# Softmax sums of two attentions: reciprocal on VectorE in place of Ln and Exp on ScalarE

### What does this kernel compute?

```python
# first attention (neighbourhood, 8 heads), no sink
p = softmax_f32(jnp.concatenate([nb_logits, ctx_logits], axis=-1))
out = einsum(p_nb, v_blk) + einsum(p_ctx, cv)
# second attention (band of 384 keys, 8 heads), one sink logit per head
p = softmax_f32(jnp.concatenate([band_logits, ctx_logits, sink_col], axis=-1))
out = einsum(p_band, v_band) + einsum(p_ctx, cv)      # the sink has no value row
```

### What was edited?

VectorE no longer copies both banks in one instruction. In the first attention it copies bank 4 and writes the reciprocal of bank 5, and then signals `o_ev`. In the second it adds exp(sink) to bank 5 on the way to `osb`, copies bank 4, signals `o_ev`, and takes the reciprocal in place. ScalarE's Ln and Exp are gone; it keeps the Exp of the sinks at the first unit. GpSimd multiplies by `osb` in place of `rstd`.

```diff
--- before.py
+++ after.py
@@ -396,7 +396,7 @@
         sq_full, sq_free, sq_add = sem("sq_full"), sem("sq_free"), sem("sq_add")
         rs_exp, tm_full, h_done, fin_norm = sem("rs_exp"), sem("tm_full"), sem("h_done"), sem("fin_norm")
         s_full, l_full, p_full, p_free = sem("s_full"), sem("l_full"), sem("p_full"), sem("p_free")
-        o_full, o_ev, o_ln, o_rec, y_done = [sem(n) for n in ("o_full", "o_ev", "o_ln", "o_rec", "y_done")]
+        o_full, o_ev, o_sum, o_rec, y_done = [sem(n) for n in ("o_full", "o_ev", "o_sum", "o_rec", "y_done")]
         r_dve, r_mul, r_done = sem("r_dve"), sem("r_mul"), sem("r_done")
         m_done, m_sg = sem("m_done"), sem("m_sg")
 
@@ -885,14 +885,6 @@
                     n = s.unit
                     if n == 0:
                         e.activation(es[:], sinks, AF.Exp).then_inc(a_es, 1)
-                        e.wait_ge(a_es, 1)
-                    if n >= 2:
-                        e.wait_ge(y_done, n - 1)
-                    e.wait_ge(o_ev, n + 1)
-                    add = 0.0 if s.br == 0 else es[:, s.c:s.c + 1]
-                    e.activation(rstd[:, n % 2, :], osb[:, n % 2, 1, :], AF.Ln, bias=add, scale=1.0).then_inc(o_ln, 1)
-                    e.wait_ge(o_ln, n + 1)
-                    e.activation(rstd[:, n % 2, :], rstd[:, n % 2, :], AF.Exp, scale=-1.0).then_inc(o_rec, 1)
                 elif what == "mg":
                     dc, t = p[1:]
                     n = dc * NT + t
@@ -1045,13 +1037,22 @@
                     e.scalar_tensor_tensor(l_tile(s), s_banks(s), 0.125, table, ALU.mult, ALU.add).then_inc(l_full, 1)
                 elif what == "PV" and p[1].final:
                     s = p[1]
-                    n = s.unit
+                    n, first_sink = s.unit, 4 * NT
                     if n == 0:
                         e.wait_ge(d_spill[4], 16)
                     if n >= 2:
                         e.wait_ge(y_done, n - 1)
                     e.wait_ge(o_full, n + 1)
-                    e.tensor_copy(osb[:, n % 2], ps[:, 4:6, :]).then_inc(o_ev, 1)
+                    if n == first_sink:
+                        e.wait_ge(a_es, 1)
+                    if s.br == 0:
+                        e.tensor_copy(osb[:, n % 2, 0, :], banks[4])
+                        e.reciprocal(osb[:, n % 2, 1, :], banks[5]).then_inc(o_ev, 1)
+                    else:
+                        e.tensor_scalar(osb[:, n % 2, 1, :], banks[5], es[:, s.c:s.c + 1], None, ALU.add).then_inc(o_sum, 1)
+                        e.tensor_copy(osb[:, n % 2, 0, :], banks[4]).then_inc(o_ev, 1)
+                        e.wait_ge(o_sum, n - first_sink + 1)
+                        e.reciprocal(osb[:, n % 2, 1, :], osb[:, n % 2, 1, :]).then_inc(o_rec, 1)
                 elif what == "mg":
                     dc, t = p[1:]
                     n = dc * NT + t
@@ -1153,9 +1154,10 @@
                 elif what == "div":
                     s = p[1]
                     n = s.unit
-                    e.wait_ge(o_rec, n + 1)
                     e.wait_ge(o_ev, n + 1)
-                    dst, o, r = yT[:, 4 * s.br + s.c, tsl(s.t)], osb[:, n % 2, 0, :], rstd[:, n % 2, :]
+                    if s.br == 1:
+                        e.wait_ge(o_rec, n - 4 * NT + 1)
+                    dst, o, r = yT[:, 4 * s.br + s.c, tsl(s.t)], osb[:, n % 2, 0, :], osb[:, n % 2, 1, :]
                     if s.br == 0 and s.t < 4:
                         dst = dst.rearrange("p (r c b) -> p r b c", r=8, b=4)
                         o, r = [a.rearrange("p (r b c) -> p r b c", r=8, b=4) for a in (o, r)]
```

### Where does the old version spend its time?

One profiled execution on the slowest core, in us unless ns is written; L12 is line 12 of the kernel. 1 busy time (PEld: TensorE's weight loads), 2 busy tenths in 40 slices (PEclk: granted clock), 3 DMA queues, 4 the chain that ended last, 5 costly groups with the idle time before them and its releaser, 6 DMA issues.

```text
span 1911.4 us, 30959 instructions; the slowest of 8 cores (1906.9 to 1911.4 us)
## 1 busy us (share of the span) xinstructions
PE 1796.7 (94%) x10123; PEld 816.5 (43%) x10123; DVE 1206.8 (63%) x1710; ACT 643.1 (34%) x943; POOL 244.5 (13%) x249
## 2 busy tenths in 40 slices
PE   2799999999999998998888999999999999999996
PEld 1344444444444344444333444444444444444442
DVE  1387666666667935666775344457776666666688
ACT  2562111111114655674886222245511111111144
POOL 1000000000003200225452000023100000000043
PEclk9899999999999999999999999999999999999998
DMA  9943323333111543532223211071031111111114
GB/s 182 226 100 56 69 42 69 65 56 56 34 34 79 144 100 70 93 82 59 65 67 83 56 34 34 6 193 45 1 67 23 34 20 26 34 34 34 34 45 176
DMA packets 21784, 130.28 MB, mean 68 GB/s; under 512 B 2560, under 2 KB 3968, under 8 KB 12672
## 3 DMA queue, kind: packets, MB, share of 16 engines
q0 software_dynamic: 12672, 74.63, 22.7%
q1 hardware_dynamic: 8960, 53.68, 8.0%
HBM read 178.67 MB, written 23.59 MB: 106 GB/s over the span
## 4 chain that ended last, share of the span: by engine, by line
PE 82%; DVE 4%; issue 4%; DMA 4%; ACT 3%; POOL 1%; another core or an unknown queue 0%; DVEq 0%; ACTq 0%; POOLq 0%; SPq 0%
PE ps L607 38%; PE ps L560 19%; PE ps L623 19%; DMA wslot<-f1w 3%; PE ps L754 2%; PE ps L712 2%; DVE tmpn L1045 2%; ACT sqb L882 2%; DMA nv_na<-vst 1%; DVE xT L983 1%; DVE xT L954 1%; PE ps L593 1%; DVE osb L1054 1%; PE ps L577 1%; POOL ssum L1151 0%
## 5 line engine op out<-in xcount | busy, mean ns | idle before, releaser
L607 PE MATMUL ps<-hT,wslot 128*128 128x512 bf16 x3520 | 837.6, 381 | 12.7 <-DMA wslot<-f1w 7.7
L983 DVE SCALAR_TENSOR_TENSOR xT<-ps,scal,xT 128x512 f32<-128x512 f32 x880 | 619.4, 744 | 184.6 <-PE ps L623 183.5
L607 PEld LDWEIGHTS ps<-hT,wslot 128*128 128x128 bf16 x3520 | 345.5, 98 | 435.6 <-issue 27.5
L623 PE MATMUL ps<-actb,wslot 128*128 128x512 bf16 x1760 | 457.7, 382 | 8.5 <-DVE xT L983 3.3
L853 ACT ACTIVATE sgb<-ps 128x512 f32<-128x512 f32 x220 | 131.2, 596 | 802.7 <-PE ps L607 802.4
L623 PEld LDWEIGHTS ps<-actb,wslot 128*128 128x128 bf16 x1760 | 169.8, 98 | 222.1 <-issue 27.2
L972 DVE TENSOR_TENSOR actb<-ps,sgb 128x512 bf16<-128x512 f32 x220 | 151.9, 691 | 165.4 <-PE ps L607 151.7
L560 PE MATMUL ps<-hT,w_g 128*128 128x512 bf16 x640 | 145.4, 380 | 0.0
L1066 DVE TENSOR_TENSOR tmpn<-ps,tmpn 128x512 f32<-128x512 f32 x80 | 55.3, 692 | 121.5 <-PE ps L560 121.5
L879 ACT ACTIVATE sqb<-tmpn 128x1024 bf16<-128x1024 f32 (+4 forms) x104 | 96.9, 948 | 65.4 <-DVE tmpn L1045 45.8
L843 ACT ACTIVATE hT<-tmpn,scal 128x512 bf16<-128x512 f32 x120 | 83.6, 717 | 79.6 <-DVE tmpn L960 79.4
(11 more groups left out here) (102 smaller groups left out, 1198.5 us busy)
## 6 DMA issues: line engine op xcount, KB each, us to landing
adas<-w_ada POOLq DMA_DIRECT2D x17, 1024.0 KB, 12.7
wslot<-f1w POOLq DMA_DIRECT2D x11, 1024.0 KB, 9.5
wslot<-f2w POOLq DMA_DIRECT2D x11, 1024.0 KB, 8.6
xT<-x_fm SPq DMA_DIRECT2D x5, 2048.0 KB, 17.4
scrX<-xT SPq DMA_DIRECT2D x5, 2048.0 KB, 7.8
xT<-scrX SPq DMA_DIRECT2D x5, 2048.0 KB, 12.9
csT<-c_cs SPq DMA_DIRECT2D x16, 512.0 KB, 3.9
y_fm<-xT SPq DMA_DIRECT2D x8, 1024.0 KB, 3.9
```

Of the source, the lines that this page charges most:

```text
L607: mm = e.matmul(banks[u.b], wv[:, c, j * 128:(j + 1) * 128], hT[:, c, tsl(t)], start=(c == 0), stop=(c == 7))
L623: mm = e.matmul(banks[u.b], wdv[:, j, dc * 128:(dc + 1) * 128], actb[k % 3][:, j, :], start=(j == 0), stop=(j == G - 1))
L983: e.scalar_tensor_tensor(xT[:, HOME[t], dc, :], banks[u.b], scal[:, ph, 2, dc, kind(t):kind(t) + 1], xT[:, HOME[t], dc, :], ALU.mult, ALU. ...
```

### How long did it take before?

| | |
|---|---|
| time, median of 3 runs | 1914.98 us (1913.76 to 1973.66) |
| profiled execution, slowest core | span 1911.4 us |
| all cores in it | 1906.9 to 1911.4 us, mean granted clock 0.980 to 0.988 |
| PE busy | 1796.7 us (94%) |
| DVE busy | 1206.8 us (63%) |
| ACT busy | 643.1 us (34%) |
| POOL busy | 244.5 us (13%) |
| chain of waits that ended last | PE 82%, DVE 4%, issue 4%, DMA 4%, ACT 3%, POOL 1% |

### Did it help?

Run time went up by 4.1%.

| | median us | kernel before, same chip | ratio, 95% interval |
|---|---|---|---|
| with the change | 1993.07 | 1914.72 | 1.0409 (1.0395 to 1.0424) |

A forecast was written before the change was run, and what follows sets the result against it. The prediction took TensorE to bound both attentions; with a 3.3 us reciprocal on VectorE, +20 us in the first, +34 in the second and 10 for late reads summed to +65 us, 1980 us, range 1922 to 2025.

The forecast's parts named there:

- What bounds: Both attentions: TensorE bounds, busy 144.6 of 150 and 107.7 of 125 us; VectorE has 51.7 and 35.8 us to spare.
- What is removed: ScalarE, both attentions: two passes per unit go, about 1.3 us, off the path because GpSimd's product is needed two units later.
- The price: VectorE's reciprocal of 512 columns: six passes assumed, 3.3 us; 0.17 us fixed plus 0.52 us per pass.
- one pass: Reciprocal in 0.69 us: VectorE gains 0.2 and 0.9 us a unit, fits its spare time; 1912 us; within 2% had 0.20.
- The second attention: Second attention: 3.5 us more VectorE work a unit, 69 us over 20 against 36 spare, +34 us, plus 10.
- the 10: Second attention: 10 us added for reads that come late behind the divide in VectorE's queue.
- The first attention: First attention: 2.8 us more VectorE work a unit, 56 us against 52 spare; eviction 1.0 us past the covered time; +20 us.
- The overrun: First attention: the eviction of 4.0 us exceeds the 3.0 us covered by the projections by 1.0 us a unit, +20 us.
- The upper case: Reciprocal of eight passes, 4.35 us: about +25 and +55 us in the attentions, with the 10 about 2005; late reads, 2025.
- The main forecast: Whole kernel with a six-pass reciprocal: +65 us, 1980 us; slower by over 2% had 0.76.

### Why was the prediction right, and where one of its terms was not?

The main cause of the 78 us is the duration of VectorE's reciprocal: 3.35 us for 128x512, 40 times, on an engine that already had 98 us of work in 150 and 89 in 125. With both reciprocals replaced by copies and all else of the change kept, the kernel took 1919.08 us against 1918.04 for the kernel before. (Lengths of an attention are taken here from the first to the last of its 20 evictions; before the change they were 141.0 and 122.5 us.)

- What bounds: the prediction said that TensorE bounds both attentions, with 52 and 36 us of spare time in VectorE. That was so before. After, VectorE bounds the second: it is busy 93% of 168 us and TensorE 74%.
- What is removed: it said that ScalarE's two passes a unit lie off the path and bring nothing. The kernel with copies for the reciprocals has neither pass, and its ratio to the kernel before is 1.0004. It also has a little more VectorE work, so a small gain could be hidden there, but none is visible.
- The price: it assumed six passes, 3.3 us, between bounds of 0.69 and 4.35 us. It measured 3.35 us. This was luck, an assumption that came out, not a reading; on one pass the forecast would have been 1912 us. The Trainium skill (VectorE: DVE Perf Modes, "First, the fixed hardware budget") says that reciprocal is an iterative divide with a repeat count of 8. The trace shows six times the time per column of a copy from PSUM, and the measurement decides.
- The second attention: it took the added work minus the spare time, 34 us, and 10 for reads that come late, 44 in all. With the change in that attention alone the kernel lost 41.7 us, and VectorE was left idle 11 us, which is where the 10 belong. The form of the sum nearly held at half the price too: with the reciprocal on half of the columns the added 2.0 us a unit nearly fit the spare time, and the attention lost 10.6 us (133.1 against 122.5), not half of 40.
- The first attention: here the term failed. It read +20 us, as 20 times the 1.0 us by which the eviction overruns the 3.0 us that the projections cover. With the change there alone the kernel lost 34.7 us. The overrun is real and larger than priced: TensorE waited 26.7 us for that reciprocal (0.3 for the eviction before), and TensorE was busy 7 us longer for the same work (143.0 against 135.6) at a granted clock of 0.94 in place of 1.00, which the prediction had put at nothing. But taking the overrun away gives little back. With the banks released after a plain copy, and the reciprocal behind it, that wait fell to 1.8 us and the attention only from 175.2 to 171.1, since the casts and bias adds of the next scores stand behind the reciprocal in VectorE's queue, and the larger copy adds 0.53 us a unit. The prediction charged late reads to the second attention alone. Cutting the reciprocal into four pieces spread over the queue brought the first attention to 163.2 us with the same busy time of VectorE. So the loss there is mostly waiting, not VectorE's sum of work, which is 142.6 us with the change, against an old length of 141.0. How it divides between the held banks and the late reads, no run shows.
- The upper case: with eight passes the prediction gave the first attention +25 us, the added work minus the spare time. By the overrun, which it used for six passes, eight would give 20 times 2.0 us, +41, and about 2021 us in place of 2005. The main forecast doesn't depend on it.

The two errors, 15 us too few in the first and 2 too many in the second, leave 1980 against 1993 us.

What stays open is TensorE's clock. In the windows of the two attentions the granted clock fell from 0.99 to 0.93 and from 0.97 to 0.88, and TensorE's busy time rose by 6.2 us (144.6 to 150.8) and by about 16.4 (107.7 to 124.0), for the same matmuls. In one place of the first attention with the change this looks so:

```profile
777.69 0.59 PE L754 MATMUL ps<-sqb,cvn 128*64 128x512 bf16 x2 [2.15 <-DVE osb L1050]
...
779.92 0.60 PE L712 MATMUL ps<-qn,ckn 64*128 64x512 bf16 x2
...
782.88 0.39 PE L712 MATMUL ps<-qn,ckn 64*128 64x512 bf16 x2
```

After TensorE had waited 2.15 us for the reciprocal, the granted clock was 0.50 from 778.6 to 780.6 us, the lower of its two levels (1.2 and 2.4 GHz), where two such matmuls take 0.60 us; from 781.5 us it was 1.00 again, and they take 0.39. After the wait of 1.17 us that ended at 788.01 it stayed at 1.00. Where the banks were released early it bore on the projections:

```profile
786.18 6.05 PE L560 MATMUL ps<-hT,w_qk 128*128 128x512 bf16 x16
```

The same 16 matmuls took 3.63 us in the kernel before; here the granted clock was 0.59 from 786.2 to 792.2 us, after 5 us in which TensorE was busy 2.35. Of the 8 us that the four spread pieces gave back against this kernel, 5 are TensorE's busy time (146.1 to 140.9). How much of the slower running only fills time in which TensorE would have waited for VectorE anyway, no run separated.

### What carries over to other kernels?

Price an operation that the trace doesn't show by bounds, and find the duration at which the forecast changes sign; here copies in the reciprocals' place were free and the reciprocals, six times as long per column, cost 4%. Then charge a long instruction twice: against the stage's spare time in its engine (added work minus idle time is the floor of the loss), and against everything that stands behind it in that engine's queue, even when its own result isn't urgent. Releasing its buffer early mostly moved the wait here (26.7 us less of it, 4 us gained), and moving work off ScalarE, which wasn't on the path, gave nothing visible back. Before calling an engine's sum of work the limit, compare it with the old length of the stage: in the first attention it fitted, and the stage still lost 34 us.

### What did the runs show of the hardware?

VectorE's reciprocal took 3.343 us for 512 columns, 1.742 for 256 and 0.940 for 128, all SBUF to SBUF: 6.25 ns a column ((3343 - 1742) / 256) and 0.14 us fixed. A copy from PSUM took 1.214 us for 1,024 columns and 0.682 for 512, 1.04 ns a column, so the reciprocal is six times as long per column. Against a copy from SBUF to SBUF of the same 128x512 it is eight times as long (3.343 against 0.420 us). The source doesn't matter to it (3.348 us from PSUM, 3.343 from SBUF), while the f32 copy of 512 columns took 0.682 us from PSUM and 0.420 from SBUF. Cutting the 512 columns into four raised the sum of durations to 3.76 us, the 0.14 us paid four times. VectorE's busy time over the first attention did not rise with it (153.0 us against 153.5), as the profile's durations of neighbours overlap: a piece of 0.94 us that starts at 779.35 is followed by the next instruction at 780.21. The Trainium skill (VectorE: DVE Perf Modes, on the TRN2 errata) says that operations with an SBUF source pay an extra cost that is fixed per instruction and not a factor. The 0.14 us is such a fixed cost, but with the source in PSUM it is the same (3.348 us for 512 columns, 1.746 for 256), so no run here shows an extra that belongs to SBUF.
